# MoE routing in another order, list of experts sent early, and the last layer's first expert weights loaded during the routing

## The diff under test

In the routing of both layers ScalarE also copies the up half of the shared expert out of PSUM, and GpSimd instead of VectorE forms the product. The matmuls that count the tokens come after the gate and up of the second tile instead of the last. On VectorE the list of experts comes first, and the weights by rank (`WK`) and the rows' numbers (`RV`) after it; `XG` is zeroed at the start. SyncE instead of ScalarE sends the list, as soon as it is there. In layer 1 the first 64 blocks belong to experts 0 to 63 in this order, with or without tokens, and only the blocks beyond an expert's first 64 tokens follow behind them. The first turn's weights are so known ahead: SyncE sends slots 0 and 1 at the start of the routing stage, and slots 2 and 3 behind the list, when the ring is free. The experts' loop of SyncE begins there at the second turn.

```diff
+        ahead_wl = [own_sem(f"s_ahead_wl{i}") for i in range(SLOTS)]
...
                 for i in range(nt):
                     e.wait_ge(s_gp, i + 1)
-                    e.activation(SGs[:, i % 2], PS[:, 2 + i % 2, 0:FE], ACT.Silu).then_inc(s_sg, 1)
+                    if i >= 2:
+                        e.wait_ge(s_h, i - 1)
+                    e.activation(SGs[:, i % 2], PS[:, 2 + i % 2, 0:FE], ACT.Silu)
+                    e.activation(UPs[:, i % 2], PS[:, 2 + i % 2, FE:2 * FE], ACT.Copy).then_inc(s_sg, 1)
...
-                e.wait_ge(s_ti, 1)
+            def sp_after(e):
+                e.wait_ge(s_bi, 1)
                 nl = 2 if t0 == 0 else 1
                 e.dma_start(blk_d[0:nl * P].rearrange("(p c) o -> p (c o)", c=nl), BEI[:, 0:nl]).then_inc(s_be, 16)
                 e.wait_ge(s_be, 16)
                 e.dma_start(EXPERT[:, 0:nl * P], blk_d[0:nl * P].rearrange("p o -> o p")).then_inc(s_be, 16)
                 e.wait_ge(s_be, 32)
+            def pool(e, ch):
+                for i in range(nt):
+                    e.wait_ge(s_sg, i + 1)
+                    if i >= 2:
+                        e.wait_ge(s_hp, i - 1)
+                    e.tensor_tensor(HS[:, i % 2], SGs[:, i % 2], UPs[:, i % 2], ALU.mult).then_inc(s_h, 1)
             def pe(e):
+                def counts():
+                    e.wait_ge(s_m, 1)
...
-                            e.wait_ge(s_h, i - 1)
+                            e.wait_ge(s_sg, i - 1)
...
+                    if i == 1:
+                        counts()
...
-                        if j == nt - 1:
-                            e.wait_ge(s_m, 1)
...
-            def shared_hidden(e, i):
-                e.wait_ge(s_sg, i + 1)
-                if i >= 2:
-                    e.wait_ge(s_hp, i - 1)
-                e.tensor_tensor(HS[:, i % 2], SGs[:, i % 2], PS[:, 2 + i % 2, FE:2 * FE], ALU.mult).then_inc(s_h, 1)
             def dve(e, ch):
                 R = slice(t0, NT)
+                ch.run(e.memset(XG, 0.0))
...
-                for k in range(TOPK):
-                    ch.run(e.scalar_tensor_tensor(out=TMP[:, R], in0=RM[:, R], scalar=float(k + 1), in1=W[:, R], op0=ALU.is_equal, op1=ALU.mult))
-                    ch.run(e.tensor_reduce(WK[:, k, R], TMP[:, R], AX.X, ALU.add))
...
+                first = 1 if t0 else 0
+                ch.run(e.tensor_scalar(NBK, CNT, float(first * CAP), None, ALU.is_gt))
+                for b in range(first + 1, nt * P // CAP):
...
                 if t0:
-                    ch.run(e.tensor_tensor_scan(CB_, ones, NBK, 0.0, ALU.mult, ALU.add))
+                    ch.add(e.tensor_tensor_scan(CB_, ones, NBK, 0.0, ALU.mult, ALU.add))
+                    ch.add(e.tensor_scalar(CA, cst("iota")[:, 0:NE], float(CAP), 1.0, ALU.mult, ALU.add))
+                    ch.run(e.tensor_scalar(TMP[:, R], pos, float(CAP), None, ALU.is_ge))
+                    ch.add(e.tensor_tensor(DEST[:, R], pos, tb(CA, NE), ALU.add))
                     ch.run(e.tensor_tensor(T64, CB_, NBK, ALU.subtract))
-                    ch.run(e.tensor_scalar(T64, T64, float(CAP), 1.0, ALU.mult, ALU.add))
-                    ch.run(e.tensor_tensor(DEST[:, R], pos, tb(T64, NE), ALU.add))
-                    ch.run(e.tensor_scalar(T64, CB_, cst("rowid"), None, ALU.is_le))
+                    ch.run(e.tensor_scalar(T64, T64, float(CAP), float((NE - 1) * CAP), ALU.mult, ALU.add))
+                    ch.run(e.scalar_tensor_tensor(out=T64, in0=cst("iota")[:, 0:NE], scalar=-float(CAP), in1=T64, op0=ALU.mult, op1=ALU.add))
...
+                    ch.add(e.tensor_scalar(v2, cst("rowid"), float(NE), cst("rowid"), ALU.is_lt, ALU.mult))
+                    ch.run(e.tensor_scalar(v1, cst("rowid"), -float(NE), None, ALU.add))
+                    ch.run(e.tensor_scalar(T64, CB_, v1, None, ALU.is_le))
                     ch.run(e.tensor_reduce(be, T64, AX.X, ALU.add))
+                    ch.run(e.tensor_tensor(be, be, v2, ALU.add))
                     ch.run(e.tensor_scalar(BEI[:, 0:1], be, float(NE - 1), None, ALU.min))
-                    ch.run(e.tensor_scalar(be, CB_[:, NE - 1:NE], 1.0 / SLOTS, None, ALU.mult))
+                    e.sem_inc(s_bi, 1)
+                    ch.run(e.tensor_scalar(be, CB_[:, NE - 1:NE], 1.0 / SLOTS, float(NE // SLOTS), ALU.mult, ALU.add))
...
-                ch.run(e.memset(XG, 0.0))
-                e.sem_inc(s_ti, 1)
-            return dict(act=act, pe=pe, dve=dve)
+                for t in tiles:
+                    ch.add(e.tensor_tensor_scan(RM[:, t, :], ones, MK[:, t, :], 0.0, ALU.mult, ALU.add))
+                ch.sync()
+                ch.run(e.tensor_tensor(RM[:, R], RM[:, R], MK[:, R], ALU.mult))
+                for k in range(TOPK):
+                    ch.run(e.scalar_tensor_tensor(out=TMP[:, R], in0=RM[:, R], scalar=float(k + 1), in1=W[:, R], op0=ALU.is_equal, op1=ALU.mult))
+                    ch.run(e.tensor_reduce(WK[:, k, R], TMP[:, R], AX.X, ALU.add))
...
+        def load_expert(sp, l, sl, x, wl):
+            W = expert_slots()
+            for off, w in ((0, "w_exp_gate"), (2048, "w_exp_up")):
+                sp.dma_start(W[:, sl, off:off + 2048].rearrange("p (h n) -> p h n", h=2),
+                             a[w][l, x].rearrange("o (h p k) n -> p (o h) (k n)", h=2, k=4)).then_inc(wl, 16)
+            sp.dma_start(W[:, sl, 4096:6144], a["w_exp_down"][l, x].rearrange("o (p k) n -> p (o k n)", k=2)).then_inc(wl, 16)
+        def load_first_experts(sp, l, done, behind_two):
+            for sl in range(SLOTS):
+                if sl == 2:
+                    behind_two()
+                    sp.wait_ge(s_wfree, done)
+                load_expert(sp, l, sl, slice(sl, sl + 1), ahead_wl[sl])
         def load_experts(sp, l, done):
             m_ = moe[l]
-            W = expert_slots()
-            per_slot = blocks_of_slots(0 if l < DEPTH - 1 else 2)
+            ahead = l == DEPTH - 1
+            per_slot = blocks_of_slots(2 if ahead else 0)
             nb = sum(per_slot)
-            sp.wait_ge(s_wfree, done)
-            n = sp.value_load(NPAIR[0:1, 0:1], min_val=1, max_val=TURNS[l == DEPTH - 1])
-            with sp.Fori(0, n) as i:
+            if not ahead:
+                sp.wait_ge(s_wfree, done)
+            n = sp.value_load(NPAIR[0:1, 0:1], min_val=1, max_val=TURNS[ahead])
+            with sp.Fori(1 if ahead else 0, n) as i:
                 for sl in range(SLOTS):
                     x = sp.value_load(EXPERT[0:1, bass.ds(i * SLOTS + sl, 1)], min_val=0, max_val=NE - 1)
                     b = sum(per_slot[:sl + 1]) - 1
                     sp.wait_ge(m_["y"][b % 2], i * (nb // 2) + (b // 2 + 1))
-                    for off, w in ((0, "w_exp_gate"), (2048, "w_exp_up")):
-                        sp.dma_start(W[:, sl, off:off + 2048].rearrange("p (h n) -> p h n", h=2),
-                                     a[w][l, bass.ds(x, 1)].rearrange("o (h p k) n -> p (o h) (k n)", h=2, k=4)).then_inc(m_["wl"][sl], 16)
-                    sp.dma_start(W[:, sl, 4096:6144], a["w_exp_down"][l, bass.ds(x, 1)].rearrange("o (p k) n -> p (o k n)", k=2)).then_inc(m_["wl"][sl], 16)
+                    load_expert(sp, l, sl, bass.ds(x, 1), m_["wl"][sl])
...
+                    if name == f"rt{DEPTH - 1}":
+                        load_first_experts(sp, DEPTH - 1, last_of[DEPTH - 1], lambda: st["sp_after"](sp))
```

More of the change, by code:

```diff
@@ L1894, in stage_route @@
             nm = f"s_ro_"
-            s_b, s_lg, s_sc, s_m, s_ct, s_ti, s_be, s_gp, s_sg, s_h, s_hp, s_he, s_yp, s_ye, s_cs = (
-                sem(nm + x) for x in ("b", "lg", "sc", "m", "ct", "ti", "be", "gp", "sg", "h", "hp", "he", "yp", "ye", "cs"))
+            s_b, s_lg, s_sc, s_m, s_ct, s_bi, s_be, s_gp, s_sg, s_h, s_hp, s_he, s_yp, s_ye = (
+                sem(nm + x) for x in ("b", "lg", "sc", "m", "ct", "bi", "be", "gp", "sg", "h", "hp", "he", "yp", "ye"))
             tiles = range(t0, NT)
@@ L1908, in stage_route @@
             HTs = ar(Q0 + 4224, 2, 2, P)
+            UPs = ar(14848, 2, FE)
             GS, RK, GMK = (sm(128 + 32 * i, NT, NG) for i in range(3))
@@ L1938, in act @@
                 e.wait_ge(s_be, 32)
-            def pe(e):
+            def pool(e, ch):
[4 more added lines that the diff above has]
+                    e.tensor_tensor(HS[:, i % 2], SGs[:, i % 2], UPs[:, i % 2], ALU.mult).then_inc(s_h, 1)
+            def pe(e):
+                def counts():
+                    e.wait_ge(s_m, 1)
+                    for t in tiles:
+                        for t2 in range(t0, t + 1):
+                            m = e.matmul(PS[:, 1, t * NE:(t + 1) * NE], cst("ones" if t2 < t else "before"), MK[:, t2, :], start=t2 == t0, stop=t2 == t)
+                    for t in tiles:
+                        m = e.matmul(PS[:, 1, 256:256 + NE], cst("ones"), MK[:, t, :], start=t == t0, stop=t == NT - 1)
+                    m.then_inc(s_ct, 1)
                 landed(e, ("router", l))
@@ L2004, in dve @@
```

(46 more changed lines are left out.)

## What the kernel has to compute

```python
def _route(u, w_router, router_bias):
    scores = jax.nn.sigmoid((u @ w_router).astype(jnp.float32))
    sel = scores + router_bias
    # 4 of 8 groups by the sum of their two best, then the 8 best experts in them
    ...
    w = jnp.take_along_axis(scores, eidx, axis=-1)
    return eidx, w / jnp.sum(w, axis=-1, keepdims=True) * ROUTED_SCALE

def _moe(u, ...):
    eidx, ew = _route(u, w_router, router_bias)
    # routed: for each of its 8 experts e, with weight ew:
    #     (silu(u @ w_gate[e]) * (u @ w_up[e])) @ w_down[e]
    shared = (jax.nn.silu(u @ w_sh_gate) * (u @ w_sh_up)) @ w_sh_down
    return shared + routed
```

## Baseline

| what | value |
|---|---|
| median of 3 runs | 3225.93 us (3225.78 to 3233.96) |
| the profiled execution, its time / its span | 3230.81 / 3229.0 us |
| busy: TensorE, VectorE, ScalarE, GpSimd | 2758.4, 1143.2, 740.1, 535.0 us |
| HBM read / written | 648.07 / 49.89 MB |
| transfers of w_exp_gate (1 MB each) in both layers | 136 |
| products of the hidden rows (one for each block) in both layers | 170 |

### One profiled run, no edit

How to read it: one execution, slowest core, us unless ns; L and a number is a source line. 1 busy time by engine, 2 the same in 40 slices (tenths; PEclk the granted TensorE clock), 3 DMA queues, 4 the chain that set the end, 5 groups by cost and what they waited for, 6 DMA issues and landing times. The chain is left out here.

```text
span 3229.0 us, 61654 instructions
## 1 busy us (share of the span) xinstructions
PE 2758.4 (85%) x23903; PEld 1665.0 (52%) x23903; DVE 1143.2 (35%) x3303; ACT 740.1 (23%) x1764; POOL 535.0 (17%) x518
## 2 busy tenths in 40 slices
PE   7888987699987799999999687797789678888885
PEld 4456546544446455555555244545677445554542
DVE  1135467500054333333333331547611422222223
ACT  1144444200001122222222112544310111111111
POOL 0000015100100232222222100013301022222221
PEclk8999988799998899999999888998899789999997
DMA  6257310022220888898888532000043199999995
GB/s 240 71 190 266 112 53 4 29 78 78 78 83 13 340 334 338 348 355 337 342 327 340 218 115 89 10 27 29 4 140 131 53 380 406 399 398 403 403 401 205
DMA packets 205963, 659.14 MB, mean 204 GB/s; under 512 B 28294, under 2 KB 40376, under 8 KB 188272
## 3 DMA queue, kind: packets, MB, share of 16 engines
q1 hardware_dynamic: 170840, 590.66, 47.7%
q0 software_dynamic: 28000, 50.64, 4.2%
q10 hardware_dynamic: 6968, 15.58, 1.4%
HBM read 648.07 MB, written 49.89 MB: 216 GB/s over the span
## 5 line engine op out<-in xcount | busy, mean ns | idle before, releaser
L2283 PE MATMUL PS<-BIG 128*64 128x256 f32 x5440 | 652.4, 394 | 77.2 <-issue 74.2
L2283 PEld LDWEIGHTS PS<-BIG 128*64 128x64 f32 x5440 | 409.2, 142 | 280.4 <-issue 105.2
L2253 PE MATMUL PS<-BIG 128*64 128x512 f32 x1360 | 329.3, 605 | 12.5 <-ACT BIG L2329 12.5
L2196 POOL DMA_INDIRECT BIG<-u_d,IXG x176 | 180.7, 1027 | 923.8 <-DVE IXG L2358 907.6
L1772 PE MATMUL PS<-UT,BIG 128*128 128x512 f32 (+1 forms) x768 | 254.3, 492 | 7.9 <-PEq L2624 4.6
L2319 ACT ACTIVATE BIG<-PS 64x256 f32<-64x256 f32 x170 | 64.0, 377 | 745.0 <-PE PS L2283 745.0
L2201 POOL DMA_INDIRECT y_d<-BIG,IXS x174 | 177.7, 1021 | 311.8 <-DVE BIG L2347 256.1
L2385 DVE TENSOR_TENSOR BIG<-BIG,PS 64x256 f32<-64x256 f32 x170 | 72.2, 425 | 394.7 <-ACT BIG L2319 394.7
L1772 PEld LDWEIGHTS PS<-UT,BIG 128*128 128x128 f32 x768 | 147.1, 193 | 114.7 <-issue 104.4
L1073 PE MATMUL PS<-UT,BIG 128*128 128x512 f32 x384 | 172.6, 604 | 0.0
L443 PE MATMUL PS<-BIG,UT 128*128 128x512 f32 (+3 forms) x480 | 168.3, 512 | 4.8 <-POOLq L2572 2.9
(11 more groups left out here) (378 smaller groups left out, 3672.0 us busy)
## 6 DMA issues: line engine op xcount, KB each, us to landing
BIG<-in_w_exp_gate SPq DMA_DIRECT2D x136, 1024.0 KB
BIG<-in_w_exp_up SPq DMA_DIRECT2D x136, 1024.0 KB
BIG<-in_w_exp_down SPq DMA_DIRECT2D x136, 1024.0 KB
BIG<-in_w_ada SPq DMA_DIRECT2D x24, 2048.0 KB, 8.7
BIG<-in_w_in SPq DMA_DIRECT2D x22, 2048.0 KB, 8.2
BIG<-y_d SPq DMA_DIRECT2D x24, 1024.0 KB, 16.0
BIG<-in_w_out SPq DMA_DIRECT2D x4, 2048.0 KB, 8.0
BIG<-mod_d ACTq DMA_DIRECT2D x12, 512.0 KB, 6.1
```

The costliest lines, as they stand in the source:

```text
L2196: e.indirect_dma_start(out=XG[:, q, :], out_offset=None, in_=u_d.rearrange("t (h n) -> (t h) n", h=2), in_offset=bass.IndirectOffsetOnAxis ...
L2253: mm = e.matmul(PS[half(c), 5 + q, :], HT[:, q, k, :], W[:, sl, w:w + 512], start=k == 0, stop=k == 1)
L2283: mm = e.matmul(PS[half(c), 2 + q, 0:FE], xt, W[:, sl, w:w + FE], start=k + hf == 0, stop=k + hf == 4)
```

## Expected

The prediction took VectorE at the stage boundary to bound layer 0, the late list and then expert-weight transfers to bound layer 1. Savings of 14 + 16 = 30 us gave 3195.5 us, range 3183 to 3214.

## On the chip

Faster: a run takes 1.0% less time than it did.

| kernel | median (lowest to highest) | profiled execution, time / span |
|---|---|---|
| before, beside the change | 3229.94 us (3225.78 to 3234.52) | 3230.81 / 3229.0 us |
| after | 3196.47 us (3195.00 to 3196.62) | 3196.31 / 3194.5 us |

The ratio is 0.9895, 95% interval 0.9872 to 0.9917: 33.5 us faster. One more execution of the changed kernel took 9218.56 us; it is left out of the range and the ratio, and without it the median is 3196.31 us.

The account below looks back on a forecast made before the run.

Parts of the forecast that it names:

- Layer 0, forecast 14 us: Layer 0's routing: the shared expert on TensorE ends last, experts start near 1042.5 instead of 1056.65, 14 us saved.
- the list travels under the rest: Layer 0's routing: the list of experts is sent while other work still runs; part of the 14 us, no size of its own.
- Layer 1, the start of the experts: Layer 1's routing: the list comes about 11 us earlier, so the experts start near 2576 instead of 2585.83.
- Layer 1, the weights ahead: Layer 1's weight stream: resumes near 2604, needs 64 x 8.4 = 538 us, ends about 3142 against 3158; 16 us, not 34.
- The way to the other side: Layer 1: experts without tokens take blocks, turns go from 17 to 18, costing 34 us, about 3230 us; one chance in ten.

## Review

### Why the prediction was right

The kernel became 33.5 us faster (3229.94 to 3196.47 us; ratio 0.9895, 0.9872 to 0.9917). The main cause is the shorter way from the routing's first matmul to the experts' start, 15.5 us in layer 0 and 10.5 us in layer 1: with the matmuls that count the tokens placed early, VectorE's work on the list of experts runs while TensorE is still at the shared expert. The first turn's weights, loaded ahead, add 4 to 7 us in layer 1. The forecast was 3195.5 us from a sum of 30 us (14 in layer 0, 16 in layer 1); the stretches that the change can have touched gave 31.0.

- **Layer 0, forecast 14 us, measured 15.5.** The forecast said that VectorE's work would vanish under the shared expert, which would then end last. It does: VectorE is done at 1022.64, the shared expert's last copy at 1032.25, the experts start at 1033.86. Before, the shared expert ended at 1038.27, and the experts had to wait for VectorE and the list until 1056.65. For the moved counts, the second copy and GpSimd the forecast let the last product come 3.5 us later; it comes 3.4 later (61.3 us after the routing began, instead of 57.9).
- **What in the change does it.** The counting matmuls behind the second tile are the key: with them behind the last tile again, VectorE idles 34.77 us for them and layer 0's routing takes 87.9 us, more than the 84.4 of the old kernel, since the old one at least did its weights by rank while it waited. (VectorE's work behind the counts is 23.6 us there instead of 15.3; the list, sent early, gives 5.4 us back, with 1.7 instead of 7.1 us between VectorE's end and the experts' start. This kernel was run once.) The products on GpSimd are needed too: with them on VectorE, at the places that were tried, the routing takes 77.1 us. Of these 8.2 us, 5.6 have arisen before the third tile, where only the first product is late: it holds up the mask and with it the counts by 2.5 us, and TensorE then takes 3.1 us longer for the same work, at a granted clock of 0.59 to 0.79 instead of 1.00 (why it fell is not shown). The late third and fourth products cost 2.5 us more. No other order on VectorE was run. The early sending of the list is worth nothing here: sent behind all of VectorE's work, the routing takes 68.89 us, as in the change. The forecast named "the list travels under the rest" as one of three parts without telling them apart. What `XG`'s zeroing at the start and SyncE as the sender are worth by themselves wasn't run.
- **Layer 1, the start of the experts, forecast near 2576 in the old kernel's time, measured 2575.3** (2530.54 + 44.79). In part this is luck. The forecast let the list come about 11 us earlier and start the experts 10 us earlier. The list is sent 13.7 us earlier after the routing's start (29.7 us instead of 43.4), 2.6 of them because it no longer waits for what stood between it and its sending, the zeroing of `XG` among it; but SyncE's six issues ahead of the boundary, which the forecast left out, take 3.4 us back. Here the early list counts: it ends last, at 2552.06, 1.0 us after the shared expert of only two tiles. Sent behind all of VectorE's work, it costs 8.0 us. With the products on VectorE the stretch is 7.2 us longer, with the counts behind the last tile 6.2. These overlap and do not add up to the 10.5.
- **Layer 1, the weights ahead.** The forecast said that a lead of a whole turn (34 us) can't be kept, because the stream stands still until the first block has freed its slot. The trace shows this pause, 14 us at a DMA share of 0.09, and an earlier one of 22 us at 0.05, while slots 2 and 3 wait for the list. The loop's first transfer comes 26.3 us after the experts' start (forecast: about 28), and the other 64 sets are issued within 527.0 us, against 557.1 for 68 before: 8.3 us from one set to the next in both (forecast: 8.4). Together the layer gained 16.2 us, forecast 16. Split, the prefetch shortens the experts' stretch by 5.7 to 7.8 us, but its six issues hold up the boundary by 3.4: without it the kernel took 3203.04 us, 6.6 more than with it. An estimate of 2 us for that, made from the trace of the change before this kernel was run, was too small by 3 (the spans differ by 5.3 us): the experts' stretch became 589.8 us, 2.0 longer than in the old kernel (587.8), and 1.0 us lies in the rest, and no run explains either.
- **The way to the other side** was an 18th turn for experts without tokens. There are 136 weight sets as before, so it didn't come.
- **What lies outside the change.** 3.5 us of the 34.5 between the two profiled spans are in stretches without any changed work: 965.0 us up to layer 0's routing in one, 972.3 in the other. The cause stays open. In the six traces these stretches go with the place of the counts, in code that is the same in all: with the counts behind the second tile the one up to layer 0's routing is 964.8 to 967.2 us and the one between the layers 732.8 to 733.8, with the counts behind the last tile (the old kernel, and the run that puts them back) 972.2 to 972.3 and 729.3 to 729.7. Nobody tested whether this is chance. In one part of the first stretch, from 400 to 500 us, the granted clock was 0.86 before and 0.90 after.

The Trainium skill, in "Perfetto Trace Analysis", section "Optimization Strategy", says that kernels sometimes have several regimes, in which the most contended engine changes, and that the gaps and what they wait for are to be looked up within the regime of interest. The trace agrees: the same early list is worth 0.0 us in layer 0 and 8.0 us in layer 1.

### What to carry to other kernels

Where two chains run side by side up to a barrier, place the one step by which they depend on each other (here the counting matmuls) as early as its input allows, and let no engine that works on the long chain owe a small product to the other, above all not ahead of that step: with such a product there TensorE was 5.6 us late at its third tile. A prefetch ahead of a stream that is bound by transfers is worth the transfers brought forward, less the pause until the first buffer comes free again and less its own issues ahead of the barrier: here 33 us of transfers (four sets at 8.3 us), less 25 us (the loop's first transfer comes 26.3 us after the experts' start instead of 1.3 to 1.5), less 3.4 us of issues, leave about 5, and the two traces with and without it differ by 4.3 at the last down projection. Of several parts of a change, ask for each stage which chain ends last; a part can be needed in one layer and idle in the next.

### What the runs showed of the hardware

The list's way to DRAM took longer with less to send. In layer 1 (one column of 128 words, 512 bytes) SyncE could issue the way back 7.3 us after the way there (2542.14 to 2549.42, and 7.4 us in the run with the list sent late); in layer 0 (two columns, 1024 bytes) it was 3.1 us. The old kernel, where ScalarE issued both, has 7.1 and 2.9 us, so it isn't the issuing engine; no run tells what it is. The Trainium skill, "DMA: Bandwidth & Descriptors", section "Anatomy of one DMA", gives a fixed cost of about 2.0 us for a DMA issued by GpSimd. The transfers here were issued by SyncE and ScalarE, so no run tests that figure itself; their 2.9 to 3.1 us in layer 0 are about 1 us above it, and their 7.1 to 7.4 us in layer 1 about 5 us.

A product of 128x256 fp32 took GpSimd 0.72 us with both inputs in SBUF, and VectorE 0.42 us.

The weights, with the gathers and scatters of rows, came at 401 GB/s over 400 us, at a DMA share of 1.01.

Eight matmuls of 128x512 took TensorE 3.70 us at a granted clock of 1.00 (2.4 GHz), and 6.07 us in a stretch where the mean granted clock was 0.59, so mostly at the lower level of 1.2 GHz. TensorE had stood still for 2.17 us before, 4.7 us ahead of that stretch; no run shows whether that brought the clock down.
